# Moving the sample state update of a hybrid decoder step out of the chunk loop, with rows spread by matmul, and value sums in one strip

## Chip, cores, metric

The kernel runs on one core of a Trainium2 chip. The metric is the device time of one execution in microseconds (us). In what follows TensorE is PE in the profile (its weight loads are PEld), VectorE is DVE, ScalarE is ACT, GpSimd is POOL, and SyncE, which issues most transfers, is SP.

## The reference

One decoder layer is computed for a prompt of 1024 tokens and for a sample group of 8 tokens (one for each of 8 sequences), all in float32: a half-weighted SwiGLU, a mixing block with two branches (RWKV-7 and differential attention), a second half-weighted SwiGLU, a final norm. Two pieces matter here, both of the sample group.

```python
def step(S, inp):                                  # RWKV-7, one token, S is (batch, head, value i, key j)
    r_t, w_t, k_t, v_t, a_t, b_t = inp             # a = -kk, b = kk * a_gate
    Sa = einsum("bhij,bhj->bhi", S, a_t)
    S = S * w_t[:, :, None, :] + Sa[..., None] * b_t[:, :, None, :] + v_t[..., None] * k_t[:, :, None, :]
    return S, einsum("bhij,bhj->bhi", S, r_t)
```

For each of the 8 sequences the state of 8 heads of 64 x 64 is read, updated once, written out (`wkv_sample`), and read against `r` to give the head's output. The prompt goes through the same recurrence from a zero state, 1024 steps, which the kernel computes in chunks of 128 tokens.

The sample group's attention reads 16 cached pages of 128 keys and values for each sequence: softmax over 2048 past positions and the new one, for two maps a head, weights `p1 - lambda * p2`, then the weighted sum of the cached values (4 heads of 128).

## The kernel before

Activations lie transposed: 128 partitions of features by 1032 columns (1024 prompt tokens, then 8 sample tokens). All weight products are matmuls of a split operand (high and low part), 128x128 by 344 columns; they fill the first 1300 us and the last 950 us and aren't touched. `HP` is 4 (pairs of RWKV heads, or attention heads), `NS` is 8 (samples), `NC` is 8 (chunks). Every DVE instruction goes through `in_turn`, which drains the engine behind it. Engines are joined by named semaphores: `ev.at(name, n)` waits for the n-th count.

Between them lie three stages, in this order.

**Prompt attention, 32 steps** (`for step in range(8 * HP)`, the query block is `step // 4`). PE issues the scores of the next step (`scores`, L1896, into banks 0 to 3), turns this step's weights (L1911), multiplies them with the values (L1923), and from step 4 on adds `weight_values(f)` (L1877): one group of four cached value pages, one group a step, two in each of the last four steps, 32 groups in all. A group is four matmuls, each 128 rows by 4 weight columns by 512 value columns; the page `j` of a group writes partitions `32 * j` to `32 * j + 3` of bank 7. After the four groups of a sample, ACT copies bank 7 out (L1041) and `turn_sums(b)` (L1885) adds the four strips and turns them, with `strip_sum` as the right side, a table of ones that DVE makes in `sample_softmax` (L1411), where it also clears bank 7 (L1410). The next scores can start when ACT has read the last ones (L1022), the turned weights wait for DVE (L1451). The value pages come by SP through a ring of two groups; a slot is free when `value_used` of its group has come.

**The chunk loop, 8 chunks and a tail** (`for c in range(NC + 1)`). Each chunk inverts a triangular matrix in five levels: PE makes T1 (L1974), ACT moves it (L1072), PE makes DX (L1989) and DY (L1994), DVE adds them (`level_sums`, L1491 and L1493), while POOL masks and PE and DVE also carry the previous chunk's solution. After level 3, DVE makes the next chunk's blocks (`blocks`, L1482 to L1484), then masks the gram products (L1563), for which PE waits. At the end of `level_sums`, DVE does one `state_step`, for 36 of the 40 levels: nine instructions for each of four head pairs, 128x512 each, which are the sample state update. The rows (kk, decay, b, k, r) that must be the same on all 64 partitions of a head are first written to memory by SP (`row_save`) and come back broadcast in a ring of two (`rowring`, element order j, b). The sample's outputs are gathered in `ysam` and copied after the loop (L1568).

**The output stage**, four head pairs, each a chain of PE sums (L1693), DVE and ACT: mean, variance, normalisation, bonus, gate. Its first sum waits for the lora weights `G2` and the gate rows `gd` (L593, L594), which SP fetches at the loop's end. Then come the attention's norm (L2156, L1597) and the merge. SP loads the merge's weights only after `state_stored` (the updated states have gone to memory), since they overlay `St`.

Of the kernel before, what the change touches and what calls it, by code (L numbers as in the profile page):

```python
# [7 lines left out]
F32 = mybir.dt.float32  # L8
# [3 lines left out]
AX = mybir.AxisListType.X  # L12
# [104 lines left out]
for _i, _piece in enumerate(SIDE):  # L117
# [21 lines left out]
     ("ck_lt", NC), ("yb_full", HP), ("merge_full", KT), ("y_moved0", 5)],  # L139
    [("x_low", 9), ("vsam_made", HP), ("z_last", ZT), ("w_ready", 32), ("ck_aka", NC), ("yb_split", HP),  # L140
# [8 lines left out]
    [("x_trans", 18), ("kv_trans", 16), ("scores_done", 32), ("ck_blocks", NC), ("o_spread", HP), ("y_trans", 9)],  # L149
# [46 lines left out]
def build(nc, A):  # L196

    ctx = ExitStack()
    with ctx:
# [40 lines left out]
        strip_sum = small[:, 52:56]  # L240
# [102 lines left out]
        rowring = at("row_ring", 2 * 512, arena + 33 * TILE)[:, :].rearrange("p (s j b) -> p s j b", s=2, b=NS)  # L343
        stm = work(512).rearrange("p (b j) -> p b j", b=NS)
        ysam = work(HP * NS).rearrange("p (h b) -> p h b", h=HP)
# [14 lines left out]
        row_save = nc.dram_tensor("row_save", (5, 2, HP, 64, NS), F32).ap()  # L360
# [143 lines left out]
        def _(sp):  # L504
# [73 lines left out]
            for done in ("kk_back", "b_back", "kp_back", "r_back"):  # L578
                sp.wait_ge(*ev.at(done, 16 * HP))
            sp.wait_ge(*ev.at("w_sample", 1))  # L580
            for n, src in enumerate((KKn[:, :, NP:NT], wsam, Bf[:, :, NP:NT], Kf[:, :, NP:NT], Rf[:, :, NP:NT])):
                for x, q in enumerate(halves):
                    sp.dma_start(row_save[n, x].rearrange("h j b -> j h b"), src[q]).then_inc(ev["rows_saved"], 16)
            sp.wait_ge(*ev.at("rows_saved", 16 * 10))
            for i in range(5 * HP):
                if i >= 2:
                    sp.wait_ge(*ev.at("row_used", i - 1))
                for x, q in enumerate(halves):
                    sp.dma_start(rowring[q, i % 2], row_save[i % 5, x, i // 5].unsqueeze(0).broadcast_to([64, 64, NS]))\
                        .then_inc(ev[f"row_back{i % 2}"], 16)  # L590
# [22 lines left out]
        def _(pool):  # L613
# [153 lines left out]

            pool.wait_ge(*ev.at("state_new", HP))
            for b in range(NS):
                pool.dma_start(A["wkv_sample"][0, b].rearrange("(h two) i j -> (two i) h j", two=2), St[:, :, b, :])\  # L770
                    .then_inc(ev["state_stored"], 16)
            pool.wait_ge(*ev.at("wkv_made", 1))
            pool.dma_start(A["wkv_prompt"][0, 0].rearrange("(h two) i j -> i h two j", two=2),
                           wfin[0:64].rearrange("i h (two j) -> i h two j", two=2)).then_inc(ev["wkv_stored"], 16)
# [28 lines left out]
        def _(act):  # L803
# [222 lines left out]
            for step in range(STEPS):  # L1026
# [121 lines left out]
        def _(dve):  # L1148
# [3 lines left out]
            def in_turn(instruction):  # L1152


                dve.drain()
# [239 lines left out]
            def sample_softmax(piece):  # L1395
# [90 lines left out]
            def level_sums(c, l):  # L1486
# [7 lines left out]
                if 1 <= level(c, l) - 1 <= 9 * HP:  # L1494
                    state_step(level(c, l) - 2)
# [14 lines left out]
            ROW_OF = [0, 0, 1, 2, 2, 3, 3, 4, 4]  # L1510

            def state_step(k):

                h, part = divmod(k, 9)
                S, n = St[:, h], 5 * h + ROW_OF[part]
                row = rowring[:, n % 2].rearrange("p j b -> p b j")
                if part in (0, 2, 3, 5, 7):
                    dve.wait_ge(*ev.at(f"row_back{n % 2}", 32 * (n // 2 + 1)))
                if part == 0:
                    in_turn(v.tensor_tensor(stm, S, row, ALU.mult).then_inc(ev["row_used"], 1))  # L1520
                if part == 1:
                    in_turn(v.tensor_reduce(sa, stm, AX, ALU.add))
                if part == 2:
                    in_turn(v.tensor_tensor(S, S, row, ALU.mult).then_inc(ev["row_used"], 1))
                if part == 3:
                    in_turn(v.tensor_tensor(stm, sa.unsqueeze(2).broadcast_to([P, NS, 64]), row, ALU.mult).then_inc(ev["row_used"], 1))
                if part == 4:
                    in_turn(v.tensor_tensor(S, S, stm, ALU.subtract))
                if part == 5:
                    in_turn(v.tensor_tensor(stm, Vf[:, h, NP:NT].unsqueeze(2).broadcast_to([P, NS, 64]), row, ALU.mult)  # L1530
                            .then_inc(ev["row_used"], 1))
                if part == 6:
                    in_turn(v.tensor_tensor(S, S, stm, ALU.add).then_inc(ev["state_new"], 1))
                if part == 7:
                    in_turn(v.tensor_tensor(stm, S, row, ALU.mult).then_inc(ev["row_used"], 1))
                if part == 8:
                    in_turn(v.tensor_reduce(ysam[:, h, :], stm, AX, ALU.add))
# [690 lines left out]
```

## Time and profile before

| | |
|---|---|
| median of 3 runs | 2954.5 us (2952.79 to 2959.92) |
| profiled execution | 2952.79 us, span in the trace 2951.1 us |
| PE busy / DVE busy / ACT busy / POOL busy | 2745.0 / 1361.3 / 658.3 / 257.1 us |
| mean granted PE clock | 0.957 of full |
| prompt attention with the value groups | about 1366 to 1579 us |
| chunk loop | about 1600 to 1877 us |
| output stage | 1882 to 1978 us |

Busy time is the sum of an engine's instructions; matmuls overlap, so a busy PE is not PE at its peak. A matmul of float32 operands shows as two records of PE. An idle time in brackets stands ahead of the instruction, with the instruction that ended it. The granted clock is that of PE alone: 1.0 is 2.4 GHz, 0.5 is 1.2 GHz.

### The profile page before, as it was taken

To read this page: it belongs to the slowest core of one execution; us is meant where nothing else is said; L and a number is where in the kernel's file an instruction comes from. 1 tells how busy PE (TensorE), PEld (TensorE's weight loads), DVE (VectorE), ACT (ScalarE), POOL (GpSimd) and SP (SyncE) were. 2 spreads that over 40 slices of the span, in tenths; PEclk is the share of its full clock that TensorE was granted. 3 is DMA by queue.
4 is the path that set the end of the run, shared out by engine and by line. 5 is a ranking of instruction groups with operands and counts; after the bars stand their busy time and mean duration, and the time that the engine had idled before them with its cause. 6 is when DMAs were issued, how large, how long until landed. Compare 5 with 4: busy or idle time off the path is not lost.

```text
span 2951.1 us, 51413 instructions
## 1 busy us (share of the span) xinstructions
PE 2745.0 (93%) x21313; PEld 2582.2 (87%) x21313; DVE 1361.3 (46%) x1339; ACT 658.3 (22%) x967; POOL 257.1 (9%) x250
## 2 busy tenths in 40 slices
PE   6999999999999999996776999669999999999998
PEld 6999999999999999993344889439999999999998
DVE  4332233233673788776553656475453322332334
ACT  4111111112311222323322232111221111111123
POOL 1000000000000232111002454100000000000000
PEclk8999999999999999997987999769999999999999
DMA  3111111111333456669534000104211111111112
GB/s 101 50 43 50 43 50 50 43 43 50 115 99 103 143 175 223 201 188 330 164 114 124 25 28 17 42 29 145 92 44 50 50 43 45 48 50 45 48 41 74
DMA packets 270203, 252.02 MB, mean 85 GB/s; under 512 B 20724, under 2 KB 216144, under 8 KB 269920
## 3 DMA queue, kind: packets, MB, share of 16 engines
q1 hardware_dynamic: 252960, 189.42, 21.5%
q0 software_dynamic: 16896, 60.33, 5.6%
q8 instruction: 113, 1.85, 0.3%
q14 instruction: 42, 0.34, 0.0%
q10 hardware_dynamic: 192, 0.07, 0.0%
HBM read 209.87 MB, written 39.90 MB: 85 GB/s over the span
## 4 chain that ended last, share of the span: by engine, by line
PE 85%; DVE 9%; ACT 2%; issue 1%; DMA 1%; SPq 0%; DVEq 0%; POOL 0%; POOLq 0%; ACTq 0%
PE ps L1670 71%; DVE small L1438 1%; ACT probs L1022 1%; PE ps L1974 1%; PE ps L1989 1%; PE ps L1693 1%; PE ps L1994 1%; DVE rstd L1583 1%; PE ps L1714 1%; PE ps L1896 1%; PE ps L2001 1%; PE ps L1911 1%; PE ps L1834 1%; PE ps L2021 1%; PE ps L2029 1%
## 5 line engine op out<-in xcount | busy, mean ns | idle before, releaser
L1670 PE MATMUL ps<-h_hi,w_hi 128*128 128x344 f32 x3072 | 991.7, 323 | 10.3 <-DVE w_lo L1160 10.3
L1670 PE MATMUL ps<-h_lo,w_hi 128*128 128x344 f32 x3072 | 980.6, 319 | 0.0
L1670 PE MATMUL ps<-h_hi,w_lo 128*128 128x344 f32 x3072 | 980.3, 319 | 0.0
L1670 PEld LDWEIGHTS ps<-h_hi,w_hi 128*128 128x128 f32 x3072 | 577.8, 188 | 25.9 <-issue 19.8
L1670 PEld LDWEIGHTS ps<-h_lo,w_hi 128*128 128x128 f32 x3072 | 577.9, 188 | 2.1 <-issue 1.9
L1670 PEld LDWEIGHTS ps<-h_hi,w_lo 128*128 128x128 f32 x3072 | 577.9, 188 | 0.0
L1670 PE MATMUL ps<-ff_hi,w_hi 128*128 128x344 f32 x1056 | 337.1, 319 | 0.0
L1670 PE MATMUL ps<-ff_lo,w_hi 128*128 128x344 f32 x1056 | 336.6, 319 | 0.0
L1670 PE MATMUL ps<-ff_hi,w_lo 128*128 128x344 f32 x1056 | 336.2, 318 | 0.0
L810 ACT ACTIVATE w_hi<-w_stage 128x1024 fp32r<-128x1024 f32 x194 | 203.8, 1051 | 479.9 <-PE ps L1670 479.9
L1160 DVE TENSOR_TENSOR w_lo<-w_stage,w_hi 128x1024 fp32r<-128x1024 f32 x194 | 239.3, 1233 | 139.4 <-ACT w_hi L810 103.8
L1670 PEld LDWEIGHTS ps<-ff_hi,w_lo 128*128 128x128 f32 x1056 | 198.2, 188 | 0.0
L1670 PEld LDWEIGHTS ps<-ff_lo,w_hi 128*128 128x128 f32 x1056 | 198.2, 188 | 0.0
L1670 PEld LDWEIGHTS ps<-ff_hi,w_hi 128*128 128x128 f32 x1056 | 198.1, 188 | 0.0
L1244 DVE SCALAR_TENSOR_TENSOR x_res<-ps,x_res 128x1032 f32 (+1 forms) x48 | 59.2, 1233 | 296.9 <-PE ps L1670 296.9
L1224 DVE TENSOR_TENSOR tmp<-ps,rstd 128x1032 f32<-128x1032 f32 x44 | 54.2, 1233 | 285.0 <-PE ps L1670 284.9
L1221 DVE TENSOR_TENSOR tmp<-ps,rstd 128x1032 f32<-128x1032 f32 x44 | 54.3, 1233 | 207.4 <-PE ps L1670 193.9
L470 ACT ACTIVATE idle<-idle 128x1 f32<-128x1 f32 x52 | 10.6, 203 | 537.8 <-DVE tmp L1226 457.0
L873 ACT ACTIVATE tmp<-tmp 128x1032 f32<-128x1032 f32 x44 | 46.9, 1066 | 340.8 <-DVE tmp L1221 340.7
L1308 DVE TENSOR_TENSOR kq_prod<-key_ring,rstd 128x2048 f32<-128x2048 f32 x32 | 92.3, 2885 | 3.4 <-issue 1.1
L1228 DVE TENSOR_TENSOR ff_lo<-tmp,ff_hi 128x1032 f32 (+1 forms) x44 | 54.3, 1234 | 70.0 <-ACT ff_hi L877 70.0
L1896 PE MATMUL ps<-k_rot,q_rot 64*128 64x512 f32 (+3 forms) x192 | 51.7, 653 | 32.3 <-ACT probs L1022 24.7
(388 smaller groups left out, 3219.1 us busy)
## 6 DMA issues: line engine op xcount, KB each, us to landing
w_stage<-in_ffn_up SPq DMA_DIRECT2D x176, 256.0 KB, 3.1
key_ring<-in_cache_k SPq DMA_DIRECT2D x128, 256.0 KB, 3.0
value_ring<-in_cache_v SPq DMA_DIRECT2D x128, 256.0 KB, 3.0
w_stage<-in_w_in SPq DMA_DIRECT2D x84, 256.0 KB, 3.3
w_stage<-in_ffn_down SPq DMA_DIRECT2D x80, 256.0 KB, 2.9
gate_save<-tmp POOLq DMA_DIRECT2D x16, 516.0 KB, 4.5
gate_ring<-gate_save POOLq DMA_DIRECT2D x16, 516.0 KB, 4.2
row_ring<-row_save SPq DMA_DIRECT2D x40, 128.0 KB, 2.9
```

The source lines that it names most:

```text
L810: sc.activation(whi[s], stg[s], ACT.Copy).then_inc(ev[f"w_high{s}"], 1)
L873: sc.activation(T[:, 0, :], T[:, 0, :], ACT.Silu).then_inc(ev["silu_made"], 1)
L1022: sc.activation(pr[:, s, m, 0:n], PSf[:, m * 1024:m * 1024 + n], ACT.Exp, bias=small[:, 16 + 4 * s + m:17 + 4 * s + m], scale=SCALE, accum ...
L1160: in_turn(v.tensor_tensor(wlo[s], stg[s], whi[s].bitcast(F32), ALU.subtract).then_inc(ev[f"w_split{s}"], 1))
L1221: in_turn(v.tensor_tensor(ch3(T[:, 0, :]), dense[0], ch3(rstd), ALU.mult).then_inc(ev["psum_free0"], 1))
L1224: in_turn(v.tensor_tensor(ch3(T[:, 1, :]), dense[1], ch3(rstd), ALU.mult).then_inc(ev["psum_free1"], 1))
L1228: in_turn(v.tensor_tensor(flat(G[1][:, ds(i, 1), :]), T[:, 1, :], flat(G[0][:, ds(i, 1), :]).bitcast(F32), ALU.subtract).then_inc(ev["ff_l ...
L1244: in_turn(v.scalar_tensor_tensor(ch3(xm), dense[s], 0.5, ch3(xm), ALU.mult, ALU.add)\ .then_inc(ev[f"psum_free{s}"], 1))
L1308: in_turn(v.tensor_tensor(prod.rearrange("p (j n) -> p j n", j=4), kring[:, f % 2], qrow[f // 4 % 2].unsqueeze(1).broadcast_to([P, 4, 512] ...
L1438: in_turn(v.tensor_reduce(top, scores[:, :, 0:n], AX, ALU.max))
L1670: last = mm(dense[s][:, j], w[w0][:, k0 + k, :], r[:, k, j * CH:(j + 1) * CH], start=(k == 0 and n == 0), stop=(k == nk - 1 and n == 2))
L1896: last = mm(PSf[:, m * 1024 + j:m * 1024 + j + w], Q[q, h, qi * P:n], Kr[q, h, j:j + w], start=True, stop=True)
```

## The change

The sample state update leaves the chunk loop. It stands behind the loop, four head pairs one after the other: DVE makes five diagonal tables (128x512), PE spreads each over the head's 64 partitions by a matmul with `block_ones` (128x128 by 512 columns) into banks 0 to 4, and DVE does the nine instructions with the rows read from PSUM, and one small copy that frees the banks. The write to memory, the broadcast reads, the ring, `ysam` and L1568 are gone. PE now waits for the last state before the output stage. POOL stores the prompt's state before it waits for the samples'. The value sums use partitions 0 to 3 of bank 7 for all sixteen pages of a sample in one accumulation, so clearing bank 7 and `strip_sum` are gone.

```diff
-            for done in ("kk_back", "b_back", "kp_back", "r_back"):
-                sp.wait_ge(*ev.at(done, 16 * HP))
-            sp.wait_ge(*ev.at("w_sample", 1))
-            for n, src in enumerate((KKn[:, :, NP:NT], wsam, Bf[:, :, NP:NT], Kf[:, :, NP:NT], Rf[:, :, NP:NT])):
-                for x, q in enumerate(halves):
-                    sp.dma_start(row_save[n, x].rearrange("h j b -> j h b"), src[q]).then_inc(ev["rows_saved"], 16)
-            sp.wait_ge(*ev.at("rows_saved", 16 * 10))
-            for i in range(5 * HP):
-                if i >= 2:
-                    sp.wait_ge(*ev.at("row_used", i - 1))
-                for x, q in enumerate(halves):
-                    sp.dma_start(rowring[q, i % 2], row_save[i % 5, x, i // 5].unsqueeze(0).broadcast_to([64, 64, NS]))\
-                        .then_inc(ev[f"row_back{i % 2}"], 16)
...
+            pool.wait_ge(*ev.at("wkv_made", 1))
+            pool.dma_start(A["wkv_prompt"][0, 0].rearrange("(h two) i j -> i h two j", two=2),
+                           wfin[0:64].rearrange("i h (two j) -> i h two j", two=2)).then_inc(ev["wkv_stored"], 16)
             pool.wait_ge(*ev.at("state_new", HP))
             for b in range(NS):
                 pool.dma_start(A["wkv_sample"][0, b].rearrange("(h two) i j -> (two i) h j", two=2), St[:, :, b, :])\
                     .then_inc(ev["state_stored"], 16)
...
-                        sc.activation(osum, PS[:, 7, :], ACT.Copy).then_inc(ev["osum_moved"], 1)
+                        sc.activation(osum[0:HP, :], PS[0:HP, 7, :], ACT.Copy).then_inc(ev["osum_moved"], 1)
...
-                    in_turn(v.memset(PS[:, 7, :], 0.0))
-                    in_turn(v.tensor_tensor(strip_sum, K("ident_stack")[:, 0:HP], K("ident_stack")[:, 32:32 + HP], ALU.add))
...
-                if 1 <= level(c, l) - 1 <= 9 * HP:
-                    state_step(level(c, l) - 2)
...
             blocks(0)
-            dve.wait_ge(*ev.at("state_loaded", 16 * NS))
-            dve.wait_ge(*ev.at("v_back", 16 * HP))
...
-            in_turn(v.tensor_copy(CUM[:, :, NP:NT], ysam))
             dve.wait_ge(*ev.at("wkv_trans", 1))
             in_turn(v.tensor_copy(wfin[0:64], ps4(6, 0, P)[0:64]).then_inc(ev["wkv_made"], 1))
+
+            dve.wait_ge(*ev.at("state_loaded", 16 * NS))
+            dve.wait_ge(*ev.at("w_sample", 1))
+            for h in range(HP):
+                for n, vec in enumerate((KKn[:, h, NP:NT], wsam[:, h, :], Bf[:, h, NP:NT], Kf[:, h, NP:NT], Rf[:, h, NP:NT])):
+                    in_turn(v.tensor_tensor(dg[:, n], K("ident_stack").unsqueeze(1).broadcast_to([P, NS, 64]),
+                                    vec.unsqueeze(2).broadcast_to([P, NS, 64]), ALU.mult).then_inc(ev["row_diag"], 1))
+                dve.wait_ge(*ev.at("rows_made", h + 1))
+                row = [PS[:, n, :].rearrange("p (b j) -> p b j", b=NS) for n in range(5)]
+                S = St[:, h]
+                in_turn(v.tensor_tensor(stm, S, row[0], ALU.mult))
+                in_turn(v.tensor_reduce(sa, stm, AX, ALU.add))
+                in_turn(v.tensor_tensor(S, S, row[1], ALU.mult))
+                in_turn(v.tensor_tensor(stm, sa.unsqueeze(2).broadcast_to([P, NS, 64]), row[2], ALU.mult))
+                in_turn(v.tensor_tensor(S, S, stm, ALU.subtract))
+                in_turn(v.tensor_tensor(stm, Vf[:, h, NP:NT].unsqueeze(2).broadcast_to([P, NS, 64]), row[3], ALU.mult))
+                in_turn(v.tensor_tensor(S, S, stm, ALU.add))
+                in_turn(v.tensor_tensor(stm, S, row[4], ALU.mult))
+                in_turn(v.tensor_reduce(CUM[:, h, NP:NT], stm, AX, ALU.add))
+                in_turn(v.tensor_copy(small[:, 62:63], param("lambda", 0)).then_inc(ev["state_new"], 1))
...
-                    last = mm(PS[32 * j:32 * j + HP, 7, :], VIEW_W[:, b, g, :], vring[:, f % 2, j, :],
-                              start=(f % 4 == 0), stop=(f % 4 == 3))
+                    last = mm(PS[0:HP, 7, :], VIEW_W[:, b, g, :], vring[:, f % 2, j, :], start=(g == 0), stop=(g == PAGES - 1))
...
-                    last = mm(PS[:, 7, h:h + 1], osum[:, h * P:(h + 1) * P], strip_sum[:, h:h + 1], start=True, stop=True)
+                    last = mm(PS[:, 7, h:h + 1], osum[0:HP, h * P:(h + 1) * P], K("ident")[0:HP, h:h + 1], start=True, stop=True)
...
             pe.wait_ge(*ev.at("ck_y_out", NC))
             pe.wait_ge(*ev.at("wkv_made", 1))
+            for h in range(HP):
+                pe.wait_ge(*ev.at("row_diag", 5 * h + 5))
+                if h:
+                    pe.wait_ge(*ev.at("state_new", h))
+                for n in range(5):
+                    last = mm(PS[:, n, :], K("block_ones"), dg[:, n].rearrange("p b j -> p (b j)"), start=True, stop=True)
+                last.then_inc(ev["rows_made"], 1)
+            pe.wait_ge(*ev.at("state_new", HP))
             pe.wait_ge(*ev.at("g2_loaded", 16))
             pe.wait_ge(*ev.at("gd_back", 16))
```

`dg` is 5 x 512 columns in the place of the first chunk buffers, `stm` 512 columns behind it.

## Rows read from the trace of the kernel before

**Rows 1.** The chain of work that ended last, shares of the span by engine.

```profile
PE 85%; DVE 9%; ACT 2%; issue 1%; DMA 1%; SPq 0%; DVEq 0%; POOL 0%; POOLq 0%; ACTq 0%
```

**Rows 2.** Busy time by stage: attention, loop, output stage; header ahead.

```profile
core 0: us, PE busy (x) PEld busy (x) DVE busy (x) ACT busy (x) POOL busy (x), PEclk, DMA share, GB/s
1366.00:1579.00 213.00, 152.76 (x904) 81.37 (x904) 117.07 (x224) 70.32 (x175) 0.00 (x0) 0.89 0.56 170
1600.00:1877.00 277.00, 255.81 (x5988) 238.44 (x5980) 156.12 (x182) 72.66 (x160) 122.84 (x94) 0.95 0.08 24
1878.00:1978.00 100.00, 53.06 (x96) 27.84 (x96) 66.14 (x41) 12.97 (x12) 0.73 (x1) 0.65 0.07 20
```

**Rows 3.** Timeline of PE in the attention stage: start, duration, line, [idle before].

```profile
1370.23 1.89 PE L1877 MATMUL ps<-value_ring,s_weights 128*4 128x512 f32 x8
...
1394.30 1.04 PE L1877 MATMUL ps<-value_ring,s_weights 128*4 128x512 f32 x8
...
1482.24 1.78 PE L1896 MATMUL ps<-k_rot,q_rot 64*128 64x512 f32 x8 [1.92 <-ACT probs L1022]
...
1490.85 3.19 PE L1896 MATMUL ps<-k_rot,q_rot 64*128 64x512 f32 x8 [2.40 <-ACT probs L1022]
...
1540.55 1.90 PE L1877 MATMUL ps<-value_ring,s_weights 128*4 128x512 f32 x16 [0.86 <-DVE q_rot L1427]
...
1553.43 1.89 PE L1877 MATMUL ps<-value_ring,s_weights 128*4 128x512 f32 x8 [3.60 <-DMA value_ring<-in_cache_v]
```

**Rows 4.** Groups by line, 1379.9 to 1540.4 us: busy, mean ns | idle before.

```profile
L1896 PE MATMUL ps<-k_rot,q_rot 64*128 64x512 f32 (+3 forms) x144 | 37.8, 641 | 20.5 <-ACT probs L1022 20.2
...
L1911 PE MATMUL ps<-const,probs 128*128 128x128 f32 x110 | 19.7, 319 | 8.4 <-DVE probs L1451 8.4
```

**Rows 5.** Timeline of weight loads of L1938, one strip of 4 columns.

```profile
1588.12 0.09 PEld L1938 LDWEIGHTS ps<-o_squares,o_select 128*4 128x4 f32 x1 [0.20 <-issue]
1588.41 0.09 PEld L1938 LDWEIGHTS ps<-o_squares,o_select 128*4 128x4 f32 x1 [0.20 <-issue]
```

**Rows 6.** Timeline of DVE in the sample softmax.

```profile
1358.18 0.48 DVE L1410 MEMSET ps<- 128x512 f32 x1 [0.22 <-issue]
...
1358.98 0.55 DVE L1412 RECIPROCAL rstd<-rstd 128x64 f32<-128x64 f32 x1
```

**Rows 7.** Timeline of DVE in the chunk loop, first, second and fourth chunk.

```profile
1620.42 0.69 DVE L1522 TENSOR_REDUCE small<-tmp 128x8 f32<-128x512 f32 x1
1621.18 6.59 DVE L1557 RECIPROCAL rstd_mix<-rstd_mix 4x1032 f32<-4x1032 f32 x1
...
1662.23 0.69 DVE L1493 TENSOR_TENSOR chunk_work<-chunk_work,ps 128x512 f32<-128x512 f32 x1 [0.24 <-PE ps L1994]
1663.01 1.10 DVE L1535 TENSOR_TENSOR tmp<-state,row_ring 128x512 f32<-128x512 f32 x1
1664.27 0.69 DVE L1482 TENSOR_TENSOR chunk_work<-ps,loop_masks 128x512 f32<-128x512 f32 x1 [0.16 <-issue]
...
1727.32 0.69 DVE L1537 TENSOR_REDUCE chunk_work<-tmp 128x8 f32<-128x512 f32 x1
1728.15 0.69 DVE L1482 TENSOR_TENSOR chunk_work<-ps,loop_masks 128x512 f32<-128x512 f32 x1
```

**Rows 8.** Timeline at the loop's end.

```profile
1877.23 0.68 DVE L1570 COPY wkv_out<-ps 64x512 f32<-64x512 f32 x1 [2.28 <-PE ps L2133]
...
1882.08 3.78 PE L1693 MATMUL ps<-cum_y,const 128*128 128x344 f32 x6 [4.88 <-DMA z_gate<-gd_save]
```

**Rows 9.** Timeline of PE in the output stage, two pairs of sums back to back.

```profile
1894.80 3.81 PE L1693 MATMUL ps<-tmp,const 128*128 128x344 f32 x6 [2.72 <-DVE tmp L1580]
...
1898.40 3.03 PE L1693 MATMUL ps<-z_gate,lora_g2b 128*128 128x344 f32 x6
...
1941.36 3.57 PE L1693 MATMUL ps<-tmp,const 128*128 128x344 f32 x6 [2.71 <-DVE tmp L1580]
...
1944.72 2.07 PE L1693 MATMUL ps<-z_gate,lora_g2b 128*128 128x344 f32 x6
```

**Rows 10.** Durations, ns min/median/max, of DVE forms of 512 columns.

```profile
L1300 DVE TENSOR_TENSOR q_diag<-const,q_sample x8: 692/693/2206, 943.5 to 1277.7; 128x512 f32<-128x512 f32 x8
...
L1535 DVE TENSOR_TENSOR tmp<-state,row_ring x4: 1089/1096/1105, 1663.0 to 1836.8; 128x512 f32<-128x512 f32 x4
```

More of the change, by code:

```diff
@@ L138 @@
     [("tok_clear", 1), ("par_moved", 2), ("lam_prod", 1), ("x_scaled", 9), ("rope_done", 8), ("z_place", ZT), ("neg_max", 32),
-     ("ck_lt", NC), ("yb_full", HP), ("merge_full", KT), ("y_moved0", 5)],
-    [("x_low", 9), ("vsam_made", HP), ("z_last", ZT), ("w_ready", 32), ("ck_aka", NC), ("yb_split", HP),
+     ("ck_lt", NC), ("row_diag", 5 * HP), ("yb_full", HP), ("merge_full", KT), ("y_moved0", 5)],
+    [("x_low", 9), ("vsam_made", HP), ("z_last", ZT), ("w_ready", 32), ("ck_aka", NC), ("state_new", HP), ("yb_split", HP),
      ("merged", KT)],
@@ L147 @@
     [("norm_inverse", HP), ("ck_s", NC + 1)],
-    [("x_trans", 18), ("kv_trans", 16), ("scores_done", 32), ("ck_blocks", NC), ("o_spread", HP), ("y_trans", 9)],
+    [("x_trans", 18), ("kv_trans", 16), ("scores_done", 32), ("ck_blocks", NC), ("rows_made", HP), ("o_spread", HP), ("y_trans", 9)],
     [("par_trans", 1), ("rstd_rows", 2), ("lam_sums", 1), ("s_sum", 1),
@@ L239, in build @@
         tok = small[:, 40:49]
-        strip_sum = small[:, 52:56]
         span = at("mid_decay", HP * NC)[:, :].rearrange("p (h c) -> p h c", h=HP)
@@ L342, in build @@
         St = at("state", 2 * KT * P, base)[:, :].rearrange("p (h b j) -> p h b j", h=HP, b=NS)
-        rowring = at("row_ring", 2 * 512, arena + 33 * TILE)[:, :].rearrange("p (s j b) -> p s j b", s=2, b=NS)
-        stm = work(512).rearrange("p (b j) -> p b j", b=NS)
-        ysam = work(HP * NS).rearrange("p (h b) -> p h b", h=HP)
+        dg = cols("row_diag", 8, 5 * 512).rearrange("p (v b j) -> p v b j", v=5, b=NS)
+        stm = cols("state_tmp", 11, 512).rearrange("p (b j) -> p b j", b=NS)
         sa = small[:, 8:16]
@@ L359, in build @@
             for name in ("q", "k", "r", "v", "kk", "b", "kp", "cum")]
-        row_save = nc.dram_tensor("row_save", (5, 2, HP, 64, NS), F32).ap()
         gd_save = nc.dram_tensor("gd_save", (P, NT), F32).ap()
@@ L771, in _ @@
                     .then_inc(ev["state_stored"], 16)
-            pool.wait_ge(*ev.at("wkv_made", 1))
-            pool.dma_start(A["wkv_prompt"][0, 0].rearrange("(h two) i j -> i h two j", two=2),
-                           wfin[0:64].rearrange("i h (two j) -> i h two j", two=2)).then_inc(ev["wkv_stored"], 16)
             pool.wait_ge(*ev.at("ya_split", HP))
@@ L1508, in next_state @@
                 in_turn(v.tensor_tensor(new, new, bc(span[:, :, p:p + 1], 64), ALU.mult).then_inc(ev["ck_s"], 1))
[L1510 to L1537, printed above, removed]
             blocks(0)
-            dve.wait_ge(*ev.at("state_loaded", 16 * NS))
-            dve.wait_ge(*ev.at("v_back", 16 * HP))
             for c in range(NC + 1):
```

## The prediction

> **What bounds the kernel now.** I read the page's chain first, then the busy times by stage, then the timelines of the stages that the change touches. The chain is PE in 85% of the span and DVE in 9% [rows 1]: the kernel is a row of PE stages, and what matters is where PE waits or slows. In the attention stage PE is busy 152.8 of 213 us, in the loop 255.8 of 277, in the output stage 53.1 of 100 with a mean clock of 0.65 [rows 2]. So the attention stage has holes into which PE work could go, the loop has few, and behind the loop PE and DVE take turns: whatever is put there counts in full. The change takes DVE work out of the stage where PE hides most of it, puts it where nothing hides it, and gives PE more to do in the attention stage.
>
> The sum below is made against the profiled execution, 2952.8 us, which is 1.7 us under the median of the runs.
>
> **Part 1: softmax.** The clearing of bank 7 and the table of ones go. They lie on DVE's own chain: from the clear to the next reciprocal are 1358.98 - 1358.18 = 0.80 us [rows 6]. The bounds are 0 and 0.8; I take **-0.8**.
>
> **Part 2: value sums in one strip.** Before, the four matmuls of a group (8 records) take 1.04 us, and two groups 1.90 [rows 3]: a further group costs 0.86, although one record streams 512 columns. One-strip matmuls of the same 4 weight columns and 344 value columns start 0.29 us apart at full clock [rows 5], so 512 columns take 0.43 a record, and 0.86 is just two records: the four strips run side by side. With all pages in one strip the eight records follow each other: 8 x 0.43 = 3.44 us a group, **2.58 more**. At the low clock all of this doubles (1.89 for a group, [rows 3]). The uncovered bound is 32 x 2.58 = 82.6 us.
>
> The Trainium skill (TensorE: Matmul & The Clock Gate, "Measured speedup vs the span model") has 3.07 times as its measured gain of four packed tiles in rows. By that figure 1.04 us would unpack to 3.19, an estimate of 2.15 more instead of 2.58, and the attention's cost would come out near 21 us instead of my 35; no row shows four of these in one strip. It is among the rivals.
>
> What covers it. In a step, the group is followed by the next scores, which wait for ACT, and by the turning, which waits for DVE.
> - The 22 groups between 1379.9 and 1540.4 us cost 22 x 2.58 = 56.8. Those two waits sum to 20.5 + 8.4 = 28.9 us there [rows 4], and each can be filled, little by little in the early steps, wholly in the late ones. A second gain: behind a wait of 2.4 us the scores run at the low clock, 3.19 us, where the same form takes 1.78 behind a wait of 1.92 [rows 3]. I count six such places between 1457 and 1535 us. With PE filled up the clock stays. Of some 1.4 us at each I take 1 us, for DVE is then the next to be waited for. So 56.8 - 28.9 - 6 = 21.9, I take 22.
> - The first two groups (from 1370.23) stand at the low clock, 1.89 instead of 1.04 [rows 3]: they cost 2 x 5.16 if it stays low. With PE streaming without holes it should rise within the first. I take 5, bounds 3.6 and 10.3.
> - The last eight come two a step. The ring's transfers are the limit there: PE waits 3.60 us for the pages [rows 3], a slot is freed by the group before, and then the low clock follows. The first pair of each cycle adds 5.16, the wait absorbs 3.6 of the second. 8 x 2.58 = 20.6, less two waits and scores back at full clock, leaves 8; bounds 4 and 20.6.
>
> Sum **+35** (22 + 5 + 8). Bounds: 82.6 with no cover, and about 15 with the clock gain in full and 4 for the last eight.
>
> **Part 3: the loop.** A state step stands behind each of 36 level sums. Behind levels 0, 1, 2 and 4, DVE then waits for PE anyway, so taking it away moves nothing. Behind level 3 it stands ahead of the blocks, DVE goes straight on to L1563, and PE waits for that. There the state step costs its start-to-start time: 1664.27 - 1663.01 = 1.26 us for a step that reads the ring, 1728.15 - 1727.32 = 0.83 for a reduction or a plain sum [rows 7]. By the order of the nine parts, chunks 0 to 6 have five of the first kind and two of the second: 7.96 us. In chunk 0 one more stands on the path, ahead of the long reciprocal: 1621.18 - 1620.42 = 0.76 [rows 7]. Together **-8.7**. Bounds: 0, and all DVE time of the update, for which 36 x 1.26 = 45 is an upper bound. The 40 broadcast transfers and SP's waits vanish too; the loop's DMA share is 0.08 [rows 2], so they are worth nothing. The moved waits for the loaded state didn't stop DVE; nothing queues behind them.
>
> **Part 4: the tail.** Before, L1570 ends at 1877.91 and the first sum starts at 1882.08, held by the gate transfer [rows 8]. Now DVE and PE go through four head pairs in between, strictly in turn: PE waits for all five tables, DVE for all five products, the next pair's tables come after the small copy, and PE takes the output sums only after the last. The gate transfer is hidden behind this, and so are POOL's eight stores and the weights behind them, due about 120 us later at the merge.
> - Tables: the same form (an identity times a broadcast column) takes 0.69 us [rows 10], 0.77 start to start as L1493 to L1535 show [rows 7]. 5 x 0.77 = 3.86. Upper bound 1.10 + 0.16 = 1.26 each, from L1535.
> - Nine operations: the four with the ring took 1.10 because of its order; POOL stood still next to the one at 1663.01. From PSUM in straight order I take the 0.69 of L1482, which reads PSUM [rows 7]: 9 x 0.77 = 6.93, and 0.24 for the copy.
> - Matmuls: 10 records of 512 columns. At full clock 10 x 0.43 + 0.18 = 4.5 us. The sums of the output stage, 128x128 weights too, show 3.81 us for 6 records of 344 behind a wait of 2.7 us, which is the low clock, and the six behind them 3.03, partly at full clock; another pair 3.57 and 2.07 [rows 9]. From start to end, 12 records (4128 columns) take 6.6 us in one and 5.4 in the other. My burst has 5120 columns, of which the last 992 would come at full clock, 0.8 us: 7.4 and 6.2, more often the slow kind. I take 7.1. Bounds 4.5, and 10 x 0.855 + 0.18 = 8.7 at the low clock throughout.
>
> A pair: 3.86 + 7.1 + 6.93 + 0.24 + 0.14 for hand-overs = 18.3; four are 73.1. The first sum starts at 1878.0 + 73.1 = 1951.1 instead of 1882.1: **+69.1**. Bounds: full clock, 4 x (4.5 - 7.1) = -10.4, so +58.7; low clock +6.4 and slow tables 20 x 0.49 = 9.8, so +85.
>
> **Sum.** -0.8 + 35 - 8.7 + 69.1 = +94.6; 2952.8 + 94.6 = 3047.4, and against the median about 3048.
>
> **Rivals.**
> - *The attention stage costs little* (21 us or less): more clock comes back than I take, or the strips gained less than I read. For it: the attention's mean clock is 0.89 [rows 2], so 23 us of 213 run at half speed for nothing. Against it: the early steps have full clock and hardly any wait. 2952.8 - 0.8 + 18 - 8.7 + 69.1 = 3030. The Trainium skill's figure above, 21 us, would give 3033.
> - *The covers don't work* (the waits move along with the scores, since ACT and DVE follow PE). Then 70 instead of 35: 3082. Against it: the waits are on instructions that finish independently of the group.
> - *The tail is slower*: low clock in all bursts and 1.26 us for the table and PSUM forms, 4 x 1.6 + 52 x 0.49 = 32 more: 3079. For it: the clock there is 0.65 [rows 2]. Against it: the durations of 0.69.
> - *Not slower*: the loop was held by DVE's state steps through all levels, and is set free. Its price is at most the 45 us of part 3 instead of 8.7: 3047 - 36 = 3011, still slower. It decides only from a loop shorter by 103 us, 37% of 277, while PE is busy for 255.8 of them.
> - *The change does nothing* would need the tail's chain to run beside the output stage, which PE's wait for the last state forbids.
>
> **How the numbers follow.** Chances: the forecast 0.68, cheap attention 0.13, covers that fail 0.08, slow tail 0.08, the loop set free 0.02, nothing 0.01. The range of 3020 to 3080 takes in the forecast with its own terms (15 to 50 for the attention, 59 to 85 for the tail), the first rival and most of the slow tail. A measurement of this kernel tells a change from none at about 0.3%, 9 us. All cases but the last end beyond +0.3%: slower 0.98, same 0.01, faster 0.01. Predicted: 3048 us.
>
> **What would show it.** In the trace after: value groups of about 3.5 us instead of 1.04, and no wait for the value pages; waits ahead of the scores nearly gone; the chunks of the loop shorter by 0.8 to 1.3 us each; between the loop and the output stage four rounds of about 18 us, in each a PE burst of about 7 us in which the clock rises, and DVE instructions of 0.69. I would be wrong if the groups stayed near 1 us, if the scores still waited as long, or if the bursts stood at 4.5 or 8.7 us.

## The result and the profile after

The kernel after takes 3040.7 us (median of 4 runs, 3038.55 to 3041.26), the kernel before in the same session 2953.6 (4 runs, 2952.75 to 2959.92): 87.1 us more, ratio 1.0287, 95% interval 1.0272 to 1.0302. The forecast was 3048, 3020 to 3080. The profiled execution of after took 3035.8 us, so the two traces differ by 83.0 us. The first output sum comes 82.98 us later (1882.08 to 1965.06): all of it lies ahead of that point, and nothing behind it moved.

First the chain of work that ended last in the kernel after, by engine and by line. It answers to [rows 1]: PE from 85 to 87%. The first entries of before's own list name no value groups; here they stand at 3% (L1846), and the row spreading (L2110) is new.

```profile
PE 87%; DVE 9%; ACT 2%; issue 1%; DMA 0%; DVEq 0%; POOL 0%; SPq 0%; POOLq 0%; ACTq 0%
PE ps L1639 69%; PE ps L1846 3%; PE ps L1942 1%; PE ps L1957 1%; PE ps L1962 1%; PE ps L1662 1%; PE ps L2110 1%; DVE rstd L1552 1%; PE ps L1864 1%; PE ps L1683 1%; DVE small L1420 1%; PE ps L1969 1%; PE ps L1891 1%; PE ps L1879 1%; PE ps L1803 1%
```

Busy time by stage in the kernel after: attention, loop, and the new stage between loop and first output sum (columns as in [rows 2]).

```profile
1366.00:1607.00 241.00, 215.35 (x902) 89.57 (x900) 114.78 (x218) 69.65 (x169) 0.00 (x0) 0.99 0.49 151
1624.00:1893.00 269.00, 254.80 (x5985) 237.67 (x5986) 116.87 (x145) 72.29 (x159) 110.14 (x87) 0.96 0.01 3
1894.00:1965.00 71.00, 26.48 (x40) 10.46 (x40) 39.49 (x61) 0.00 (x0) 0.89 (x1) 0.71 0.04 13
```

Against [rows 2]: in the attention stage PE is busy 215 us instead of 153 and its clock is 0.99 instead of 0.89. The loop lost 39 us of DVE work, but only 8 us of its length. In the new stage PE is busy 26 us and DVE 39 us of 71, hardly ever at once.

| us | before | after | change | forecast |
|---|---|---|---|---|
| start to first value group | 1370.23 | 1365.78 | -4.45 | -0.8 |
| value groups to the sums of squares behind them | 211.92 | 241.62 | +29.7 | +35 |
| from there to the loop's first product | 17.52 | 17.09 | -0.4 | 0 |
| loop, to the copy of the last state | 277.56 | 269.08 | -8.5 | -8.7 |
| that copy to the first output sum | 4.85 | 71.49 | +66.6 | +69.1 |

Of the -4.45, 3.5 are there ahead of any changed instruction: the same DVE instruction starts at 1335.41 in before (L1357) and at 1331.90 in after (L1341). The removed clearing and table give 0.9. The 3.5 us are a difference of single executions, nearly as large as the gap between the 83.0 us of the traces and the 87.1 us of the medians.

**Attention, from the timeline.** PE in the kernel after, one late step and the last groups (it answers to [rows 3]):

```profile
1506.67 1.58 PE L1891 MATMUL ps<-w_trans,v_tok 128*128 128x128 f32 x12 [0.56 <-ACT w_trans L1014]
1508.18 3.60 PE L1846 MATMUL ps<-value_ring,s_weights 128*4 128x512 f32 x8
1511.70 1.78 PE L1864 MATMUL ps<-k_rot,q_rot 64*128 64x512 f32 x8
...
1585.11 7.03 PE L1846 MATMUL ps<-value_ring,s_weights 128*4 128x512 f32 x16 [0.68 <-DVE q_rot L1409]
...
1600.64 3.60 PE L1846 MATMUL ps<-value_ring,s_weights 128*4 128x512 f32 x8 [1.10 <-DMA value_ring<-in_cache_v]
```

A group takes 3.60 us for 1.04. The scores follow it with no bracket at all, in 1.78 us; in [rows 3] they had 1.92 or 2.40 us of waiting ahead of them and took up to 3.19. Grouped by line over the middle steps (1378.2 to 1557.8 us), it answers to [rows 4]:

```profile
L1864 PE MATMUL ps<-k_rot,q_rot 64*128 64x512 f32 (+3 forms) x144 | 31.0, 538 | 0.1
...
L1879 PE MATMUL ps<-const,probs 128*128 128x128 f32 x110 | 16.8, 284 | 1.9 <-DVE probs L1433 1.5
```

20.5 us of waiting became 0.1, 8.4 became 1.9. The sum can be closed for the three parts of the stage with the busy times of the two kernels, before first:

```profile
1370.23:1380.05 9.82, 8.87 (x37) 3.17 (x36) 4.91 (x14) 2.35 (x10) 0.00 (x0) 0.58 0.87 330
1380.05:1540.55 160.50, 113.50 (x700) 62.31 (x700) 94.26 (x180) 56.36 (x139) 0.00 (x0) 0.94 0.51 150
1540.55:1582.15 41.60, 28.73 (x168) 15.52 (x169) 15.62 (x25) 11.27 (x23) 0.00 (x0) 0.81 0.66 195
```

and the same three stretches of the kernel after:

```profile
1365.78:1378.29 12.51, 11.56 (x38) 3.36 (x37) 4.91 (x14) 2.35 (x10) 0.00 (x0) 0.91 0.80 292
1378.29:1557.87 179.58, 160.86 (x700) 69.64 (x700) 94.25 (x180) 56.69 (x139) 0.00 (x0) 0.99 0.45 135
1557.87:1607.40 49.53, 43.15 (x169) 16.68 (x169) 15.61 (x25) 11.24 (x23) 0.00 (x0) 1.00 0.59 177
```

The three grew by 2.7, 19.1 and 7.9 us (forecast 5, 22 and 8). In the middle one the value records went from 22.9 to 80.7 us of busy time (+57.8), yet PE's busy time grew by only 160.86 - 113.50 = 47.4: 10.4 us less for everything else. Of these the scores (37.8 to 31.0) and the turning (19.7 to 16.8) give 9.7, the same instructions done faster, with the granted clock at 0.99 and not 0.94; the rest is that records overlap more. PE's idle time fell from 47.0 to 18.7, of which the two waits above make 26.9. So 57.8 - 10.4 - 28.3 = 19.1.

**Loop.** DVE in the kernel after at the start of the third chunk's blocks (it answers to [rows 7]): from the level sum straight to the blocks.

```profile
1684.70 0.69 DVE L1475 TENSOR_TENSOR chunk_work<-chunk_work,ps 128x512 f32<-128x512 f32 x1 [0.24 <-PE ps L1962]
1685.55 0.69 DVE L1464 TENSOR_TENSOR chunk_work<-ps,loop_masks 128x512 f32<-128x512 f32 x1 [0.16 <-issue]
```

From block to block (L1464) a chunk now takes 30.96 to 30.98 us behind the first. Before it took 33.59, 32.15, 31.73, 31.74, 32.16 and 32.14. Behind the 33.59, which is 2.6 more, this is 1.2 us more where the step behind level 3 read the ring and 0.77 where it didn't, close to the 1.26 and 0.83 of [rows 7].

**Tail.** One of the four rounds in the kernel after, tables, burst, the nine operations (six of them left out) and the copy:

```profile
1897.55 0.69 DVE L1525 TENSOR_TENSOR row_diag<-const,r_mix 128x512 f32<-128x512 f32 x1
1898.39 7.26 PE L2110 MATMUL ps<-row_diag,const 128*128 128x512 f32 x10 [4.85 <-DVE row_diag L1525]
1905.68 0.69 DVE L1530 TENSOR_TENSOR state_tmp<-state,ps 128x512 f32<-128x512 f32 x1 [7.44 <-PE ps L2110]
1906.44 0.69 DVE L1531 TENSOR_REDUCE small<-state_tmp 128x8 f32<-128x512 f32 x1
...
1911.79 0.69 DVE L1538 TENSOR_REDUCE cum_y<-state_tmp 128x8 f32<-128x512 f32 x1
1912.55 0.15 DVE L1539 COPY small<-par 128x1 f32<-128x1 f32 x1
...
1916.67 6.67 PE L2110 MATMUL ps<-row_diag,const 128*128 128x512 f32 x10 [11.03 <-DVE row_diag L1525]
```

The brackets show the turns: DVE waits 7.44 us for PE, PE 11.03 us for DVE. The four bursts take 7.26, 6.67, 6.35 and 6.20 us, the rounds 18.4 to 17.2.

### The profile page after: what moved, and what is told of

It reads as the page before. It is cut to its first block, busy times and chain, and to the rows that moved or that the text cites. A ratio compares the mean times of both kernels' runs of the same rounds, so it can differ in the third digit from the quotient of the medians.

```text
span 3034.1 us, 51486 instructions
## 1 busy us (share of the span) xinstructions
PE 2831.4 (93%) x21353; PEld 2597.7 (86%) x21353; DVE 1360.5 (45%) x1360; ACT 658.5 (22%) x967; POOL 249.5 (8%) x250
## 4 chain that ended last, share of the span: by engine, by line
PE 87%; DVE 9%; ACT 2%; issue 1%; DMA 0%; DVEq 0%; POOL 0%; SPq 0%; POOLq 0%; ACTq 0%
PE ps L1639 69%; PE ps L1846 3%; PE ps L1942 1%; PE ps L1957 1%; PE ps L1962 1%; PE ps L1662 1%; PE ps L2110 1%; DVE rstd L1552 1%; PE ps L1864 1%; PE ps L1683 1%; DVE small L1420 1%; PE ps L1969 1%; PE ps L1891 1%; PE ps L1879 1%; PE ps L1803 1%
## 5 line engine op out<-in xcount | busy, mean ns | idle before, releaser
L1846 PE MATMUL ps<-value_ring,s_weights 128*4 128x512 f32 x256 | 117.3, 603 | 4.8 <-DVE q_rot L1409 3.7
L1846 PEld LDWEIGHTS ps<-value_ring,s_weights 128*4 128x4 f32 x256 | 20.2, 87 | 79.1 <-issue 74.6
```

What stands on the lines that cost most here:

```text
L1846: last = mm(PS[0:HP, 7, :], VIEW_W[:, b, g, :], vring[:, f % 2, j, :], start=(g == 0), stop=(g == PAGES - 1))
```

## The experiments

Each was timed beside runs of the kernel before on the same chip, and the differences below are against their median: 2954.1 us for experiments 1 to 4, 2954.8 for 5 to 8, 2951.2 for 9 and for the combined run under 7.

**1. The update behind the loop, value sums as before.** The kernel after with the four strips (and the clearing, `strip_sum` and the wider copy back):

```diff
-                    last = mm(PS[0:HP, 7, :], VIEW_W[:, b, g, :], vring[:, f % 2, j, :], start=(g == 0), stop=(g == PAGES - 1))
+                    last = mm(PS[32 * j:32 * j + HP, 7, :], VIEW_W[:, b, g, :], vring[:, f % 2, j, :],
+                              start=(f % 4 == 0), stop=(f % 4 == 3))
```

> The kernel after with the value sums (and the softmax) as they were before, in four strips; the sample state update stays behind the loop. Theory (the parts add, each where the trace shows it): attention stage and softmax as before, loop 8.5 us shorter, 66.6 us more between loop and output sums, so the kernel before + 58 us, 3011 to 3012. Rival 1, the parts are coupled (the loop or the tail got their size from what the attention stage left of the clock): off from 58 by more than 5 us. Rival 2, the attention stage really cost nothing and the tail all of it: + 83 to 87.

Measured: 3011.9 us, ratio 1.0202 (1.0187 to 1.0218), +57.9. Loop 269.40 us (before 277.56), copy to first sum 69.06 (before 4.85, after 71.49). The 2.4 us to the kernel after are the bursts', which take 5.97 to 6.03 us here for the same instructions. DVE in this kernel, its wait for the second burst:

```profile
1892.68 0.69 DVE L1533 TENSOR_TENSOR state_tmp<-state,ps 128x512 f32<-128x512 f32 x1 [6.11 <-PE ps L2114]
```

The attention stage, which is that of before, took 208.24 us in this trace and 211.92 in that of before, and the two whole traces are only 51.7 us apart. So single traces differ by some 4 us in one stage, and the medians carry the sums.

**2. The value sums alone in one strip.** The kernel before with the reverse of that edit, and the clearing, `strip_sum` and the wider copy gone:

> The kernel before with only the value sums in one strip. Theory: value groups of 3.60 us in place of 1.04, 29.7 us more from the first value group to the cumulative sums behind the attention, softmax 0.8 less, nothing else: the kernel before + 29, 2982 to 2983. Rival 1 (covers follow PE): + 70. Rival 2 (21 us or less, cheap attention): + 20 or less. Rival 3: the stages behind change too, since the clock is higher: off from + 29 while the attention stage alone shows + 29.7.

Measured: 2982.7 us, ratio 1.0098 (1.0083 to 1.0114), +28.6; from the first value group to the sums of squares 242.15 us, where the kernel after has 241.62. 28.6 and 57.9 make 86.5, and the whole change costs 87.1: the parts add. That rules out cheap attention at 20 us and failing covers at 70. In this one trace the loop took 281.58 us for 277.56, with nothing changed in it; the median, 28.6 for 29 expected, doesn't show a further cost.

**3. The steps stay in the loop, but off the path.**

```diff
-                if 1 <= level(c, l) - 1 <= 9 * HP:
-                    state_step(level(c, l) - 2)
+                for k in STEPS_BEHIND.get((c, l), ()):
+                    state_step(k)
...
+            places = [(0, 1), (0, 4)] + [(c, l) for c in range(1, NC) for l in (0, 1, 1, 2, 4)]
+            STEPS_BEHIND = {}
+            for k in range(9 * HP):
+                STEPS_BEHIND.setdefault(places[k], []).append(k)
```

> The kernel before with the same 36 state steps inside the loop, none of them behind level 3 and none ahead of the long reciprocal of chunk 0: chunk 0 has one behind levels 1 and 4, chunks 1 to 7 have one behind levels 0, 2 and 4 and two behind level 1. Theory (only the steps ahead of the next blocks lie on the path): the loop gets the 8.5 us back that taking the whole update out of it gave: the kernel before - 8.5, about 2945, ratio 0.997. Rival 1: every state step costs a little wherever it stands (DVE is the loop's bound): gain 0 to 2 us. Rival 2: two steps in a row behind level 1 fill DVE's wait of 3.2 us with ring waits and delay level 2: slower than before.

Measured: 2945.0 us, ratio 0.9969 (0.9958 to 0.9979), -9.0. The chunks take 30.96 us as in the kernel after, though DVE is as busy as before. DVE in this kernel, the two steps behind level 1 and the next level's sum:

```profile
1679.65 0.69 DVE L1537 TENSOR_REDUCE chunk_work<-tmp 128x8 f32<-128x512 f32 x1
1680.41 1.11 DVE L1520 TENSOR_TENSOR tmp<-state,row_ring 128x512 f32<-128x512 f32 x1
1683.58 0.69 DVE L1491 TENSOR_TENSOR chunk_work<-chunk_work,ps 128x512 f32<-128x512 f32 x1 [2.06 <-PE ps L1994]
```

Behind both steps DVE still waits 2.06 us for PE. So it was not the amount of DVE work that held the loop, but its place: ahead of the next blocks and, in chunk 0, of the long reciprocal.

**4. Two strips.** The kernel before with pages 0 and 2 of a group in one strip, 1 and 3 in the other. The sample's sums then also take in what `turn_sums` leaves in the two strips not written, so its attention output is wrong; the instructions are as many and as long.

```diff
-                    last = mm(PS[32 * j:32 * j + HP, 7, :], VIEW_W[:, b, g, :], vring[:, f % 2, j, :],
-                              start=(f % 4 == 0), stop=(f % 4 == 3))
+                    last = mm(PS[32 * (j % 2):32 * (j % 2) + HP, 7, :], VIEW_W[:, b, g, :], vring[:, f % 2, j, :],
+                              start=(g < 2), stop=(g >= PAGES - 2))
```

> The kernel before with the value pages in two strips (pages 0 and 2 of a group in one, 1 and 3 in the other), all else as before. Each group takes 4 x 0.43 + 0.18 = 1.9 us in place of 1.04, 0.86 more, 27.5 us for 32 groups. Theory (the waits ahead of scores and turning cover the first us of each group wholly): the middle groups cost nothing, the first two 1.7 to 3.5, the last eight 0 to 4: kernel before + 2 to + 7. Rival 1 (cost in proportion, the same share of each added us shows as in one strip: 29.7 of 82.6): + 10. Rival 2 (strips of one matmul stream don't run side by side unless there are four): a group takes 3.5 us and the cost is that of one strip, + 29.

Measured: 2951.8 us, ratio 0.9997 (0.9988 to 1.0007), no difference. PE in this kernel, one step, and the busy times of the whole attention stage:

```profile
1465.52 1.89 PE L1877 MATMUL ps<-value_ring,s_weights 128*4 128x512 f32 x8 [0.78 <-DVE q_rot L1427]
1467.33 1.57 PE L1896 MATMUL ps<-k_rot,q_rot 64*128 64x512 f32 x8
```

```profile
1366.81:1578.48 211.67, 162.41 (x903) 79.14 (x903) 114.80 (x218) 70.22 (x171) 0.00 (x0) 0.98 0.57 169
```

The groups take 1.89 us, so the strips do run side by side in pairs, and 32 of them were to cost 27 us more. The stage is as long as before (211.67 and 211.92). The value records are busy 63.1 us instead of 36.1, but PE as a whole only 162.4 instead of 151.1. Of the 27.0 us 15.7 came back from the other records, which run faster (clock 0.98 for 0.89), and 11.3 went into waits. The theory gave 2 to 7 us; it had left the clock out.

**5. One strip, each value matmul twice.** Against the kernel of experiment 2:

```diff
-                    last = mm(PS[0:HP, 7, :], VIEW_W[:, b, g, :], vring[:, f % 2, j, :], start=(g == 0), stop=(g == PAGES - 1))
+                    for again in range(2):
+                        last = mm(PS[0:HP, 7, :], VIEW_W[:, b, g, :], vring[:, f % 2, j, :],
+                                  start=(g == 0 and again == 0), stop=(g == PAGES - 1 and again == 1))
```

> One strip as in the run of the strips alone, and each value matmul done twice into the same sums, so that the sample's attention output is doubled (that part of the result is changed). A group takes 7.0 us in place of 3.60, 32 x 3.44 = 110 us more work on PE. Theory (the one strip has used up what the waits could hide: of the waits ahead of scores, turning and value pages only 3 us are left): 107 us more than the one-strip kernel's 2982.7, about 3090. Rival (a fixed share of the added work shows, 29.7 of 82.6 us): + 39, about 3022.

Measured: 3093.1 us, ratio 1.0463 (1.0446 to 1.0479), 110.4 more than with one strip; the attention stage 347.99 us, 105.8 more, for 109.6 more busy time of the value records. Its loop, too, took 4 us longer than that of before (281.52 for 277.56). PE in this kernel, one group (16 records now), and the scores of 512 columns of the whole stage, which wait no more:

```profile
1508.80 7.03 PE L1875 MATMUL ps<-value_ring,s_weights 128*4 128x512 f32 x16
```

```profile
L1894 PE MATMUL ps<-k_rot,q_rot 64*128 64x512 f32 x96 | 26.1, 632 | 0.0
```

The three runs are one curve: the first 27 us of added PE work cost nothing, the next 54 cost 30, the last 110 cost 106. A fixed share it isn't.

**6. Tables ahead.** The kernel after with two sets of tables:

```diff
+            def tables(h):
...
+            tables(0)
             for h in range(HP):
...
+                if h + 1 < HP:
+                    tables(h + 1)
                 dve.wait_ge(*ev.at("rows_made", h + 1))
```

> The kernel after, with two sets of tables: DVE makes the tables of the next pair while PE spreads the rows of this one; all else as after. Theory (in the tail PE and DVE take turns, so every us of DVE put beside a burst of PE is won): three sets of five tables, 3.9 us each, leave the path, - 11.7 us against the kernel after, tail 71.5 to about 60, total about 3029. Rival 1: the burst of PE slows DVE's tables or DVE's tables slow the burst (shared memory ports): gain under 8 us. Rival 2: the shorter pauses let PE keep its clock: bursts fall from 6.2 to 7.3 us towards 4.5 and the gain reaches 15 us or more.

Measured: 3029.4 us, 11.3 less than the kernel after, ratio to before 1.0257 (1.0242 to 1.0273); copy to first sum 58.61 us for 71.49. DVE and PE side by side in this kernel:

```profile
1915.16 0.69 DVE L1529 TENSOR_TENSOR row_diag<-const,kk 128x512 f32<-128x512 f32 x1
1915.21 6.26 PE L2119 MATMUL ps<-chunk_work,const 128*128 128x512 f32 x10 [7.20 <-DVE small L1548]
1915.94 0.69 DVE L1529 TENSOR_TENSOR row_diag<-const,decay_sample 128x512 f32<-128x512 f32 x1
```

Neither slows the other: the tables stay at 0.69 us.

**7. PE kept busy in the tail.** The kernel after with matmuls of no use in PE's waits:

```diff
             for h in range(HP):
+                for again in range(12 if h else 4):
+                    mm(PS[:, 7, :], K("block_ones"), masks[:, 0:512], start=True, stop=True)
                 pe.wait_ge(*ev.at("row_diag", 5 * h + 5))
```

> The kernel after, with matmuls of no use (block_ones by the loop's masks into bank 7) on PE while it would wait for the tables: 4 ahead of the first burst, 12 ahead of each other. At full clock 12 take 10.3 us, less than the 11.1 us of the wait. Theory (a burst of 6.2 to 7.3 us is ten records of 512 columns that begin at the low clock after the pause): the bursts fall to 4.5 us, the tail loses 26.5 - 18 = 8.5 us, total about 3032. Rival 1: the length is not the clock's (weight loads, PSUM or the tables' reads): bursts stay above 6 us, and the total is that of the kernel after or more. Rival 2: the matmuls of no use start at the low clock and overrun the wait: the tail gets longer.

Measured: 3032.4 us, ratio 1.0263 (1.0247 to 1.0278), 8.3 less than the kernel after by the medians; copy to first sum 63.14 us, 8.35 less. PE in this kernel:

```profile
1902.41 3.67 PE L2107 MATMUL ps<-loop_masks,const 128*128 128x512 f32 x8 [0.87 <-DVE wkv_out L1518]
1906.31 4.56 PE L2112 MATMUL ps<-row_diag,const 128*128 128x512 f32 x10 [0.22 <-DVE row_diag L1525]
1910.70 10.46 PE L2107 MATMUL ps<-loop_masks,const 128*128 128x512 f32 x24
```

The same ten records take 4.56 us, the full-clock bound of the prediction, with waits of 0.2 to 0.7 us ahead of the bursts. The granted clock of this stretch is 0.97, and 0.71 in the kernel after. The clock is then the whole reason for 6.2 to 7.3. Experiments 6 and 7 together, with 7 matmuls of no use instead of 12 (a single execution):

> The kernel after with tables ahead and PE kept busy, both (7 matmuls of no use ahead of each later burst, whose wait is now 7.2 us). Theory (the two causes add: turns of PE and DVE, and bursts at the low clock): a pair is 4.56 for the burst, 7.2 for the nine operations and the copy, 0.1 for hand-overs, 4 x 11.9 + 3.9 + 0.5 = 52 us from loop to first sum, where after has 71.5, tables ahead 58.6, kept busy 63.1. Rival: they share their gain (with tables ahead the pauses are already short enough for the clock): 55 us or more.

Measured: 3022.4 us, copy to first sum 51.59 us: the gains add but for 1.3 us (12.9 and 8.35 make 21.2, 19.9 are found). Even so there are 47 us more between copy and first sum than before, for an update that the loop hides wholly (experiment 3).

**8. A later wait for the gate rows.** Experiment 3 and, in the output stage:

```diff
-            pe.wait_ge(*ev.at("g2_loaded", 16))
-            pe.wait_ge(*ev.at("gd_back", 16))
...
+                if h == 0:
+                    pe.wait_ge(*ev.at("g2_loaded", 16))
+                    pe.wait_ge(*ev.at("gd_back", 16))
                 column_sums(1, G2[:, h * P:(h + 1) * P], gd).then_inc(ev["g_made"], 1)
```

> The kernel before with the state steps off the path (as in the run of that) and PE's waits for the lora weights and the gate rows moved behind the first three sums of the first pair, to the matmuls that use them. Theory: the 4.1 to 5 us ahead of the first sum go, since the transfers need 4.5 us and are first used some 15 us later; with the 9 us of the loop the kernel stands 13 us under the kernel before, 2941, ratio 0.9955. Rival: PE's next wait (square, bonus or the root's table) absorbs it: 2945 as without.

Measured: 2939.1 us, ratio 0.9953 (0.9939 to 0.9967), -15.7. The copy is followed by the first sum after 0.79 us instead of 4.85. The first pair's sums also kept the full clock, and the second's did not, as PE shows in this kernel:

```profile
1866.85 1.97 PE L1698 MATMUL ps<-cum_y,const 128*128 128x344 f32 x6 [0.82 <-DVE wkv_out L1575]
1871.24 2.00 PE L1698 MATMUL ps<-tmp,const 128*128 128x344 f32 x6 [2.42 <-ACT tmp L1112]
...
1888.00 3.59 PE L1698 MATMUL ps<-cum_y,const 128*128 128x344 f32 x6 [8.30 <-DVE tmp L1594]
1894.01 3.21 PE L1698 MATMUL ps<-tmp,const 128*128 128x344 f32 x6 [2.42 <-ACT tmp L1112]
```

**9. The output stage kept busy.** Experiment 8 and the finding of experiment 7:

```diff
+            def keep_busy(n):
...
+                for _ in range(n):
+                    mm(PS[:, 7, :], K("block_ones"), const[:, 0:512], start=True, stop=True)
...
             for h in range(HP):
+                if h:
+                    keep_busy(9)
...
                 column_sums(0, K("block_ones"), CUM[:, h, :]).then_inc(ev["y_sum"], 1)
+                keep_busy(2)
```

and 2 more behind the second sum, 7 behind the last pair.

> The run with the late gate wait, and matmuls of no use (block_ones by constants, 128x512, 0.86 us each at full clock, into bank 7) in PE's waits of the output stage: 9 ahead of the first sum of pairs 1 to 3, 2 behind each of the first two sums, 7 ahead of the spread. Theory (what the tail showed holds here: after a wait of 2.4 to 8.3 us the sums run at the low clock, 3.59 and 3.21 us where pair 0 has 1.97 and 2.00): of the four sums of a pair the first two lie on the path, so 3 x (1.62 + 1.21) = 8.5 us, and 1 to 3 us at the spread: 2939.1 - 10 = 2929, ratio to before 0.992. Rival 1: the matmuls of no use overrun a wait or slow DVE's reads of PSUM: 2939 or more. Rival 2: the clock doesn't hold through waits broken in this way: gain under 3 us.

Measured: 2932.8 us against 2951.2, ratio 0.9935 (0.9921 to 0.995): below the kernel before, and more so below the kernel after. It is 18.4 us under its own runs of before, where experiment 8 was 15.7 under its own; the two intervals overlap, so the gain over experiment 8 rests on the traces. PE in this kernel, the second pair (same instructions as above):

```profile
1881.89 7.89 PE L2147 MATMUL ps<-const 128*128 128x512 f32 x18
1890.35 2.00 PE L1698 MATMUL ps<-cum_y,const 128*128 128x344 f32 x6 [0.57 <-DVE tmp L1594]
...
1895.67 2.00 PE L1698 MATMUL ps<-tmp,const 128*128 128x344 f32 x6 [1.59 <-ACT tmp L1112]
```

All sums take 1.90 to 2.00 us. From first sum to spread it is 87.35 us for 93.05, 5.7 less. That is under the 8.5 expected. The first sum of a pair saves 1.6 us, but the second starts 5.32 us behind it for 6.01 (1888.00 to 1894.01 in experiment 8), 0.7 less; with the 1.2 of the second sum a pair gains 1.9, three times. DVE in this kernel shows what is late next:

```profile
1891.43 1.23 DVE L1596 TENSOR_TENSOR ya_lo<-tmp,ya_hi 128x1032 fp32r<-128x1032 f32 x1 [1.13 <-ACT ya_hi L1116]
...
1893.28 1.23 DVE L1582 SCALAR_TENSOR_TENSOR tmp<-ps,cum_y 128x1032 f32<-128x1032 f32 x1
```

The sum is done at 1892.35, and DVE, still with the pair before, takes it up at 1893.28.

## Why the prediction was right, and where it was off

- **The bound and the side.** As forecast: work that PE or DVE does in turns behind the loop counts in full (+66.6 of the 83.0), and the loop returned little. The rivals are ruled out by runs: cheap attention (at most 21 us) and failing covers (70) by experiment 2, the loop set free by 45 us by experiment 3. The slow tail is ruled out by the trace: each table and PSUM form takes 0.69 us, the bursts are below 8.7.
- **Value groups.** 3.60 us, 2.56 more a group, for 2.58 forecast. The Trainium skill's 3.07 times (TensorE: Matmul & The Clock Gate, "Measured speedup vs the span model") is measured on four tiles packed in rows. The four column strips here gain more: 3.60 over 1.04 is 3.46, and a further group, 3.43 for 0.86, is 4.0 times. For this kernel the measurement decides.
- **Cover.** The two waits that I named gave 26.9 us (forecast 28.9), and with the wait ahead of the value groups it was 28.3. The clock was the mis-sized term. I counted six places at 1 us, for the scores alone, and they gave 6.8 (37.8 us in [rows 4] against 31.0); the turning gave 2.9 (19.7 against 16.8), which I hadn't counted. Over the whole stage the value records are busy 81.2 us more and all other PE work 16.7 less. So the middle steps cost 19.1 for 22. The first two groups cost 2.7 for 5: in the kernel after the clock rose within the first (4.68 us for it, 3.60 for the second), and the scores behind each took 0.70 us for 1.23. With both the stage cost 29.7 and not 35. I also forecast no wait for the value pages; one of 1.10 us is left.
- **Loop.** The sum, 8.7 against 8.5, was right; its division was not wholly. Chunks 2 to 6 fit the step costs (1.2 or 0.77 each). Chunk 1 gave 2.6 where one ring step of 1.26 was counted, chunk 0 only 0.9 where 2.0 was. In chunk 0 of after PE's first products run at the low clock longer (L1969 2.08 us for 1.16 in L2001 of before). Right behind the next blocks, which counts to chunk 1, it is before that runs low (L2007 1.11 us behind a wait of 1.04, after has 0.66 behind 0.58). In experiments 1 and 3, where these products took 1.16 and 1.27, chunk 0 took 26.93 and 27.13 for 28.87: the 1.94 and 1.74 there come near the 2.02 forecast.
- **Tail.** A round was forecast at 18.3 and took 18.4, 17.7, 17.4 and about 17.2. Tables, operations and copy fit to 0.1 us. The burst was taken at 7.1 each, "more often the slow kind"; only the first was: 7.26 fell to 6.20, 26.5 for 28.4 in all, and in experiment 1 all four took 6.0. Why the length varies within 6.0 and 7.3 stays open. (Five of the nine operations read the ring in the kernel before, not four as the prediction has it; its price of 0.69 for each holds.) That the length is the clock's was an inference from the output stage's sums ([rows 9]), and experiment 7 shows it.
- **The sum.** The forecast was +94.6 and the traces differ by 83.0. Of the 11.6 between them 5.3 are the attention stage's, 2.5 the tail's and 3.6 the start's, nearly all of it ahead of any change. The forecast median is nearer, 7.3 us off, only because the medians lie 87.1 apart: that part is luck.

## What to carry to other kernels

Put work where the engine that sets the time waits anyway, and check the place and not the amount: 36 DVE steps cost 9 us in the loop, for the seven that stood ahead of the next chunk's blocks and one ahead of the long reciprocal. They cost nothing when those eight were moved to other levels, and 66 us behind the loop. Where TensorE has holes, added matmuls are first paid by waits and by the clock that they keep up, so their cost is a curve (nothing, then half, then all), and one point of it says little about the next. On a chain where TensorE answers in short bursts, matmuls of no use in its waits can pay for themselves.

## What the runs showed of the hardware

- Two column strips ran a group of four matmuls in 1.89 us, four strips in 1.04, one in 3.60.
- Bursts of the same ten records of 512 columns take 4.56 us at full clock; behind waits of 4.9 to 11 us they take 5.97 to 7.26. Six records of 344 take 1.97 to 2.00, or 3.59 behind a wait of 8.30. The Trainium skill (TensorE: Matmul & The Clock Gate, "Part 1: The HAM clock gate") describes an engine that starts at 1.2 GHz after idling and reaches 2.4 GHz under sustained work; the traces agree, with the granted clock of the tail at 0.71 in the kernel after and 0.97 in experiment 7.
- DVE reads PSUM in straight order at 0.69 us for 512 columns, as fast as tables from SBUF. The operand of the ring in order j, b takes 1.08 to 1.11 for the same columns in most steps, and up to 1.90 in some (L1520 at 1676.87 in before, with POOL at work beside it).
- From the last chunk's blocks to the copy of the state, after and experiments 1, 6 and 7 have the same instructions and took 53.2, 54.6, 55.7 and 55.7 us. PE runs at the low clock for longer in the slower ones (L2018 takes 1.28 us in after, 1.97 in experiment 7). In the attention stage the kernels with four strips took 208.24 to 212.26 us. A difference of 2 to 4 us between two single traces of these kernels therefore says little.
